# A weight stream loaded in transfers of 2 MB in place of 1 MB

## The edit

The 14 tiles of the ring become one tensor; the stream in HBM is laid out so that each partition has the data of two neighbouring units side by side. One transfer fills two slots (2048 KB, 16384 contiguous bytes per partition) and raises one semaphore for both. It is issued once both slots are free. Unit 52, the last, is still loaded alone. What reads the units, the signals that free slots and the gathers stay per unit.

```diff
--- before.py
+++ after.py
@@ -45,6 +45,7 @@
 
 UNIT = 2048
 RING = 14
+PAIRS = RING // 2
 LHS_RING = 4
 W_IN = ("qi", "ka", "qa", "va", "kr", "qr", "vr", "gr")
 
@@ -93,7 +94,7 @@
         def sem(name):
             return ctx.enter_context(nc.semaphore(name))
 
-        ring = [sb(f"ring{s}", UNIT) for s in range(RING)]
+        ring = sb("ring", RING, UNIT)
         h = sb("h", KC, TE)
         keep = sb("keep", KEEP_W)
         tab = sb("tab", TAB_W)
@@ -177,7 +178,7 @@
         ident, same_token, iota = kept("ident"), kept("same_token"), kept("iota")
 
         def unit(n):
-            return ring[n % RING]
+            return ring[:, n % RING, :]
 
         def made(part):
 
@@ -207,7 +208,7 @@
         c_loaded, keep_loaded, x_loaded = sem("c_loaded"), sem("keep_loaded"), sem("x_loaded")
         rows_cleared, rows_loaded, cols_loaded = sem("rows_cleared"), sem("rows_loaded"), sem("cols_loaded")
         kiwi_loaded, tab_loaded, x_own_loaded = sem("kiwi_loaded"), sem("tab_loaded"), sem("x_own_loaded")
-        slot_loaded = [sem(f"slot_loaded{s}") for s in range(RING)]
+        pair_loaded = [sem(f"pair_loaded{i}") for i in range(PAIRS)]
         gathered = [sem(f"gathered{s}") for s in range(RING)]
         u_gathered = [sem(f"u_gathered{i}") for i in range(N_SPLIT)]
         v_gathered = [sem(f"v_gathered{i}") for i in range(N_SPLIT)]
@@ -276,15 +277,17 @@
             sp.dma_start(c_col[:], c_cols).then_inc(c_loaded, 16)
             sp.dma_start(keep[:], keep_in).then_inc(keep_loaded, 16)
             sp.dma_start(h[:], xT).then_inc(x_loaded, 16)
-            for n in range(N_UNITS):
+            for n in range(0, N_UNITS, 2):
+                both = min(2, N_UNITS - n)
                 if n >= RING:
-
-                    sp.wait_ge(*used(n - RING))
+                    for m in range(n, n + both):
+                        sp.wait_ge(*used(m - RING))
                 if n == FIRST_UNIT["in", "qi"]:
                     sp.dma_start(tab[:], tables).then_inc(tab_loaded, 16)
                 if n == FIRST_UNIT["in", "va"]:
                     sp.dma_start(x_own[:], x_rows).then_inc(x_own_loaded, 16)
-                sp.dma_start(unit(n)[:], stream[n]).then_inc(slot_loaded[n % RING], 16)
+                at = n % RING
+                sp.dma_start(ring[:, at:at + both, :], stream[n // 2, :, 0:both, :]).then_inc(pair_loaded[at // 2], 16)
             sp.wait_ge(out_ready, 1)
             sp.dma_start(out, wide_junk[:]).then_inc(stored, 16)
             sp.wait_ge(stored, 16)
@@ -303,7 +306,7 @@
                     pool.wait_ge(eid_ready, EIDS_AT.index(j) + 1)
                 pool.wait_ge(*used(n - RING))
                 if j < N_WHOLE:
-                    pool.indirect_dma_start(out=unit(n)[:], out_offset=None, in_=experts,
+                    pool.indirect_dma_start(out=unit(n), out_offset=None, in_=experts,
                                             in_offset=bass.IndirectOffsetOnAxis(ap=eid[:, j:j + 1], axis=0)
                                             ).then_inc(gathered[j % RING], 16)
                 else:
@@ -476,7 +479,7 @@
                 for k in range(KC):
                     n = FIRST_UNIT["modT", ROW_MODS[i]] + k // 2
                     if k % 2 == 0:
-                        e.wait_ge(slot_loaded[n % RING], 16 * (n // RING + 1))
+                        e.wait_ge(pair_loaded[n % RING // 2], 16 * (n // RING + 1))
                     w = unit(n)[:, D * (k % 2):D * (k % 2) + D]
                     last = e.tensor_tensor_reduce(w, w, c_row[:], 1.0, 0.0, ALU.mult, ALU.add, mod_col[:, i, k:k + 1])
                     if k % 2:
@@ -1036,6 +1039,8 @@
         "kiwi_in": w_in[0][:, kiwi_cols].reshape(KC, P, KIWI).transpose(1, 0, 2),
         "experts": np.concatenate([u_emb[0], v_emb[0]], axis=1),
     }
+    odd = common["stream"][:N_UNITS % 2]
+    common["stream"] = np.concatenate([common["stream"], odd]).reshape(-1, 2, P, UNIT).transpose(0, 2, 1, 3)
     common = {name: np.ascontiguousarray(a) for name, a in common.items()}
     maps = []
     for core in range(CORES):
```

## The computation

```python
mod = silu(c) @ w_ada + b_ada                      # six modulations
h = rmsnorm(x, norm_mix_g) * (1 + sc_m) + sh_m
qa, ka, va, qi, ki, wi, qr, kr, vr, gr = split(h @ w_in)
att = dsa_attention(...)                           # indexer keeps the top 64 keys
ret = retention_group(qr, kr, vr, gr)
x = x + gt_m * (concat([att, ret]) @ w_out)
h = rmsnorm(x, norm_ffn_g) * (1 + sc_f) + sh_f
sc = einsum((h @ w_pq), sub_keys)                  # 8 heads, two halves of 128 keys
top_s, eid = top 16 of the sums of the two top 16
x = x + gt_f * sum(softmax(top_s) * gelu(u_emb[eid] . h) * v_emb[eid])
out = rmsnorm(x, norm_final_g)
```

## Baseline

| what | before |
|---|---|
| measured time, median of 3 (range) | 289.88 us (289.17 to 290.13) |
| span of the profiled execution, slowest core | 289.3 us |
| spans of the 8 cores | 284.7 to 289.3 us |
| TensorE, VectorE busy | 170.6 us, 135.8 us |
| moved by DMA, mean rate | 91.82 MB, 317 GB/s |
| chain that ended last: DMA, PE, DVE | 57%, 21%, 9% |
| stream: issues, KB each, median us from issue to landing | 53, 1024.0, 32.3 |

### Profiler output for the unedited kernel

One profiled execution on the slowest core, in us unless ns is written; L12 is line 12 of the kernel. 1 busy time (PEld: TensorE's weight loads), 2 busy tenths in 40 slices (PEclk: granted clock), 3 DMA queues, 4 the chain that ended last, 5 costly groups with the idle time before them and its releaser, 6 DMA issues.

```text
span 289.3 us, 3360 instructions; the slowest of 8 cores (284.7 to 289.3 us)
## 1 busy us (share of the span) xinstructions
PE 170.6 (59%) x1335; PEld 76.9 (27%) x1335; DVE 135.8 (47%) x349; ACT 36.9 (13%) x88; POOL 41.0 (14%) x44
## 2 busy tenths in 40 slices
PE   3494287994999999967375787007223322423433
PEld 3361146443643464443110062001000000000000
DVE  2033023089952986823300039997454445454642
ACT  2610030000104000132000023031000000000020
POOL 3000000000000000000000005757433234400000
PEclk9999859997799999997966559755555555555555
DMA  6999999999999999999999998999999999999960
GB/s 136 309 326 351 336 346 328 343 351 327 340 340 324 327 340 332 352 339 339 341 341 349 345 330 280 263 317 348 336 344 327 340 338 344 342 339 336 309 220 19
DMA packets 13838, 91.82 MB, mean 317 GB/s; under 512 B 1696, under 2 KB 2096, under 8 KB 3328
## 3 DMA queue, kind: packets, MB, share of 16 engines
q1 hardware_dynamic: 8496, 57.72, 59.7%
q0 software_dynamic: 5328, 33.90, 35.3%
HBM read 91.49 MB, written 0.13 MB: 317 GB/s over the span
## 4 chain that ended last, share of the span: by engine, by line
DMA 57%; PE 21%; DVE 9%; SPq 5%; POOL 3%; issue 3%; ACT 1%; POOLq 0%; DVEq 0%
DMA ring<-stream 33%; PE ps L759 14%; DMA ring<-experts,eid 13%; DMA ring<-experts,half_id 12%; SPq L287 4%; PE ps L767 1%; POOL ring L306 1%; PE ps L749 1%; PE ps L968 1%; POOL ring L315 1%; DVE shared L685 1%; DVE shared L608 1%; PE ps L839 1%; PE ps L936 1%; PE ps L949 1%
## 5 line engine op out<-in xcount | busy, mean ns | idle before, releaser
L968 PE MATMUL ps<-ring,lhs 128*32 128x256 f32 x256 | 34.6, 630 | 68.7 <-DVE lhs L676 62.1
L685 DVE CUSTOM_DVE_ANT_0 shared<-ring,shared 128x1024 f32<-128x1024 f32 x32 | 39.2, 1225 | 41.3 <-DMA ring<-experts,eid 37.3
L306 POOL DMA_INDIRECT ring<-experts,eid x28 | 29.9, 1067 | 199.5 <-PE ps L724 172.8
L759 PE MATMUL ps<-ring,h 128*128 128x512 f32 x128 | 56.2, 595 | 0.0
L968 PEld LDWEIGHTS ps<-ring,lhs 128*32 128x32 f32 x256 | 7.3, 140 | 95.7 <-issue 85.5
L759 PEld LDWEIGHTS ps<-ring,h 128*128 128x128 f32 x128 | 23.8, 190 | 28.4 <-issue 28.3
L481 DVE CUSTOM_DVE_ANT_0 ring<-ring,c_row 128x1024 f32<-128x1024 f32 x24 | 28.0, 1219 | 3.4 <-DMA ring<-stream 3.4
L724 PE MATMUL ps<-ring,c_col 128*32 128x256 f32 x192 | 13.1, 404 | 11.3 <-DMA ring<-stream 11.3
L936 PE MATMUL ps<-ring,hfT 128*32 128x512 f32 x64 | 14.2, 993 | 7.1 <-DMA ring<-stream 6.5
L410 ACT ACTIVATE gelus<-dots 128x1 f32<-128x1 f32 x32 | 6.5, 203 | 82.1 <-DVE dots L685 82.1
L322 ACT ACTIVATE shared<-ps 128x512 f32<-128x512 f32 x13 | 7.3, 596 | 69.9 <-PE ps L767 26.1
(11 more groups left out here) (186 smaller groups left out, 167.6 us busy)
## 6 DMA issues: line engine op xcount, KB each, us to landing
ring<-stream SPq DMA_DIRECT2D x53, 1024.0 KB, 32.3
h<-xT SPq DMA_DIRECT2D x1, 1152.0 KB, 9.2
tab<-tables SPq DMA_DIRECT2D x1, 544.0 KB, 30.5
ring<-experts,eid POOLq DMA_INDIRECT x28, 32.7
kiwi<-kiwi_in POOLq DMA_DIRECT2D x1, 288.0 KB, 10.7
keep<-keep_in SPq DMA_DIRECT2D x1, 139.0 KB, 3.3
x_own<-x_rows SPq DMA_DIRECT2D x1, 128.0 KB, 31.8
ring<-experts,half_id POOLq DMA_INDIRECT x8, 33.8
```

The costliest lines, as they stand in the source:

```text
L306: pool.indirect_dma_start(out=unit(n)[:], out_offset=None, in_=experts, in_offset=bass.IndirectOffsetOnAxis(ap=eid[:, j:j + 1], axis=0)).t ...
L685: e.tensor_tensor_reduce(u_prod, unit(n)[:, 0:D], h_spread, 1.0, 0.0, ALU.mult, ALU.add, dots[:, j:j + 1]).then_inc(dot_ready, 1)
L759: last = e.matmul(ps[:, banks[c], :], h[:, k, P * c:P * c + P], block_w, start=(k == 0), stop=(k == KC - 1))
L968: last = e.matmul(ps[quarter(dq), EXPERTS, 0:DQ], lhs[j % LHS_RING][:], unit(n)[:, first:first + DQ], start=(j == 0), stop=(j == N_GATHERS ...
```

## On the chip

Run time went up by 0.99%.

| | before | after |
|---|---|---|
| time, median | 290.0 us (289.17 to 290.76) | 293.02 us (292.74 to 293.36) |
| ratio, 95% interval | | 1.0099 [1.0067, 1.0132] |
| span of the profiled execution (spans of the cores) | 289.3 us (284.7 to 289.3) | 291.0 us (285.9 to 291.0) |
| first gather issued, mean of 8 cores | 174.88 us | 177.37 us |
| scores against the keys begin, mean of 8 cores | 168.19 us | 170.78 us |

The kernel became 1.0% slower. The DMA idle time is the sum of (1 - DMA share) x 2 us over windows of 2 us. It grew by 3.1 us, which is about the loss. The last block of the projection is the work on what lands last: unit 47 before, units 46 and 47 after.

What follows compares the result with a forecast made beforehand. The prediction took the kernel to be bound by its transfers, with DMA engines busy throughout 131 to 164 us. It summed 289.9 + 1.9 - 0.7 = 291.1 and predicted 291.0 us, between 288.4 and 292.6.

Steps and rivals of the forecast that it cites:

- no price for the shallower ring: Ring refill by pairs: holding freed slots back costs perhaps one or two units of a backlog of ten, no hole in the stream.
- nothing from fewer issues: Issuing of stream transfers: halving the number of issues frees nothing that was waited for, so no gain.
- the main cause, 1.9 us: End of query projection: last two units arrive together, two blocks of 1.93 us follow instead of one, first gather 1.9 us later.
- the keys add nothing more: Scores against the keys: keys land about 3 us later, near 170, but scores would begin near 170.5 anyway; no added time.
- a gain of 0.4% of the stream's 172 us ... 0.7 us: Whole stream: doubling the contiguous runs again from 8 KB was estimated to gain 0.4% of 172 us, 0.7 us.

## Looking back

### Why the direction was right and the size was wrong

The prediction was 291.0 us, slower by about 1.1 us, with an upper bound of 292.6; 293.02 us were measured (before 290.0 us). The main cause of the loss is that the last two units of the query projection became usable only together: a single wait that does just this, put into the kernel before, made it slower by a ratio of 1.0068 [1.0032, 1.0105]. The experiments ran on a second chip, where the kernel before takes 294.9 us. Times of single steps below are means of the 8 cores in one profiled execution of a kernel.

**Right, as far as the runs show: no price for the shallower ring, nothing from fewer issues.** It held that slots freed in pairs would not empty the queue, because transfers wait some 32 us in it. The DMA share stays at 1.00 up to 164 us after the change, and the time from issue to landing is 33.0 us. TensorE runs later in the middle of the kernel (on core 2 the query projection begins at 153.95 us, 145.15 before), but it catches up with the stream, and waits 2.73 us there for the last two units of the projection. No run changed the refill by pairs, or the number of issues, alone.

**Right: the main cause, 1.9 us.** The stream sets the pace until the last unit of the query projection is there. From then on a chain of dependent steps runs (the projection's last block, two copies, a transpose, the scores, the top-k) up to the numbers of the experts, and without these no gather can be issued. Meanwhile the DMA engines live on what is left of the stream, five units. In the changed kernel the last two units of the projection become usable together, so two blocks of 1.93 us stand behind the last landing in place of one. It was forecast to delay the first gather by 1.9 us; the block on what lands last grew from 1.85 to 3.55 us, and the first gather went from 174.88 to 177.37 us, 2.5 us later. The forecast 1.9 us is the part of the block; the rest is in the two steps that failed, below. Behind it the gathers came late, and the DMA engines, which were idle for 1.4 us there, are idle for 4.5 us. After the gathers start the transfers are the limit to the end, so the loss stays. The kernel before with a single wait added, that TensorE uses unit 46 only when unit 47 is there too, became slower by about 2.0 us (ratio 1.0068; 1.70 us by medians) with every transfer as it was. With the projection, the keys and the gate loaded one by one again, and pairs up to there, the ratio was 1.0023 on that chip, where the whole change gave 1.0128 [1.0071, 1.0184].

**Wrong by some tenths: the keys add nothing more.** They come about 3 us later, as first half of a pair with a unit of the gate, and were expected to be there before the late projection lets their scores begin. In the changed kernel the scores waited for the keys' transfer on 7 of 8 cores, 0.36 us more in the mean than for the copy ahead of them; on the second chip on 6 of 8 cores, 0.77 us more. Before the change no core waited for them. With the keys and the gate alone taken out of the pairs no core waited for them either, and the kernel still had a ratio of 1.0090 [1.0061, 1.0120], so most of the loss is not theirs; whether the rest to 1.0128 is noise or theirs, the overlapping intervals don't tell.

**Wrong: the step "a gain of 0.4% of the stream's 172 us ... 0.7 us".** This term was taken off the time for longer contiguous runs. It was estimated from the rate of the tail, taken as runs of 4 KB, and that of the stream with 8 KB. But the tail is not all runs of 4 KB: the kernel issues 28 gathers of whole rows (8 KB) and 8 of half rows, 36 issues in all, and between 250 and 283 us before the change only 1248 - 224 = 1024 packets, 4.2 of 9.8 MB, were of 4 KB:

```profile
DMA packets 1926, 9.76 MB, mean 296 GB/s; under 512 B 224, under 2 KB 224, under 8 KB 1248
```

Between 20 and 160 us the mean rate of the cores went from 338.4 to 340.3 GB/s on the first chip (+0.6%), a little more than estimated; but on the second chip it was 334.7 GB/s for the changed kernel, against 336.0 for the kernel before with the one wait added (one profiled execution of each). A gain in rate ahead of the projection's end is also no gain by itself, because what ends the wait is the last of the sixteen parts of a transfer, and these drifted apart: late in the stream (landings from 150 to 174 us) a transfer's first and last part land 3.9 us apart before and 6.0 us after, by the semaphore's events. On the second chip it was 4.6 us for the kernel with one wait and 6.4 us for the changed one. Some DMA engines are ahead, and the projection still waits for the one that is last: its last block began at 164.44 us, where it began at 163.78 us before, so what it waits for landed 0.7 us later and not earlier. On the second chip it began at 167.1 to 167.3 us in the three kernels with long runs (16 KB for each partition) and at 165.3 to 166.1 us in the three with runs of 8 KB.

So the first gather's 2.5 us are about 0.7 us of later landing, 1.7 us of longer block and 0.4 us of waiting for the keys, less 0.2 us in the steps between. In the time of the kernel, in place of -0.7 us there was a further loss of about 1 us (2.84 us for the whole change less 1.70 us for the one wait, by medians on the same chip; the intervals of the two ratios overlap), which with the main cause makes the whole.

The Trainium skill says in "DMA: Bandwidth & Descriptors", section "Why a DMA increments its semaphore by 16 and not by 1", that the engines of one transfer finish independently and that only the full 16 means that all data have landed. The trace agrees that they finish independently: the sixteen landings lie 3.9 and 6.0 us apart. The Trainium skill also says in "Perfetto Trace Analysis", section "DMA Optimizations", that larger transfers use HBM bandwidth better, with steps from 2 KB to 4 or 8 KB as its example. Here, from 1 to 2 MB a transfer and from 8 to 16 KB for each partition, +0.6% on one chip and -0.4% on the other is all that could be seen.

**Open.** That the drift is what costs the last microsecond is argued from the landings, not shown. The later landing of the projection's last units goes with long runs in all the kernels traced, but the three kernels with long runs on the second chip also had the lower rates (333.5 to 334.8 GB/s, against 335.1 to 336.0), so drift and rate are not separated. With long runs up to unit 39 and single units behind, the drift was still 5.9 us and 0.7 us (0.1 to 1.3) were left of the loss, which fits; but there the refill by pairs was in the kernel too. Pairs made of two 1 MB transfers, with the refill by pairs and without long runs, gave 1.0085, between the kernel before with nothing but waits for both units of every pair (1.0068) and the whole change (1.0128), with overlapping intervals.

### What to carry to other kernels

In a kernel bound by its stream, look for the place where the stream's last useful piece starts a chain that must end before the next transfers can be issued: what arrives there should be small, even if all else is large, because the work on the last piece lies bare behind its landing. Here a transfer twice as large was worth nothing, with the queue full already and a rate that hardly changed; half to two thirds of the loss came from one wait among all those of the kernel. What comes right behind such a piece, here the keys, must not be held back by its neighbour either. A higher rate ahead of such a join does not pay unless the last part of the transfer lands earlier too: here the rate was 0.6% higher and that part landed 0.7 us later.

### What the runs showed of the hardware that was not expected

With 2 MB transfers in runs of 16 KB the DMA engines of one core drift further apart than with 1 MB in runs of 8 KB: the spread of the sixteen landings was 3.4 us between 80 and 100 us and 3.9 us between 150 and 174 us before, and 4.7 and 6.0 us after (means of 8 cores); the kernels with 16 KB runs on the second chip, where the experiments ran, had 5.9 to 6.4 us late in the stream, those with 8 KB and refills by single units 4.6 to 4.8 us. What part the length of the runs, the size of the transfer and the refill by pairs have in it was not separated. The two chips differ by 1.7% in the kernel before (290.0 and 294.9 us), and, by one profiled execution of each kernel, in the sign of what longer runs do to the rate.
